# Recurrent layer of a streaming encoder: ScalarE reads the newest unit's projections ahead of the older units' copies, and TensorE awaits the last forget values at the first value product

### What does this kernel compute?

```
z = x @ w_in                       # hq, hf, hi, hg, fq, fk, fv, ffg = split(z)
lf = log(lb + (1 - lb) * sigmoid(hf));  k = (1 - lb) * sigmoid(-hf)
# recurrent heads, in chunks; b = cumsum(lf) within a chunk
A = einsum(exp(b_t - b_s) * q_t, k_s)          # s <= t
o = A @ v + (q * exp(b)) @ S
S = exp(b_last) * S + (k * exp(b_last - b))^T @ v
o = rms_norm(o) * sigmoid(hg)
# forgetting attention; F = cumsum of log_sigmoid(ffg + bias)
p = softmax(q.k / sqrt(128) + F_t - F_s);  o = p @ v
```

### What does the change do?

In ACT's loop over the units `f_exp(h + 1)` (for m = 1) and `q_copy(h + 1)` (for m = 3) are placed ahead of `unit_b(u - 1)` and `unit_c(u - 2)`. `f_log` and `b_steps` stay behind them. On PE the wait for the last tile of the forget values, `fv_sb[4]`, is taken away from in front of the attention and placed in `att_values`, for the first unit, in front of its value product.

```diff
@@ att_values
                 pe.wait_ge(*pT_b[n])
+                if n == 0:
+                    pe.wait_ge(*fv_sb[4])
@@ ahead of attention(0, 20), PE
             pe.wait_ge(*fkt_sb[4])
-            pe.wait_ge(*fv_sb[4])
             pe.wait_ge(*ogT_sb[19])
@@ ACT, loop over the units
+                if h + 1 < HH and m == 1:
+                    f_exp(h + 1)
+                if h + 1 < HH and m == 3:
+                    q_copy(h + 1)
                 if u >= 1:
                     unit_b(u - 1)
                 if u >= 2:
                     unit_c(u - 2)
-                if h + 1 < HH:
-                    if m == 1:
-                        f_exp(h + 1)
-                    elif m == 2:
-                        f_log(h + 1)
-                    elif m == 3:
-                        q_copy(h + 1)
-                        b_steps(h + 1)
+                if h + 1 < HH and m == 2:
+                    f_log(h + 1)
+                if h + 1 < HH and m == 3:
+                    b_steps(h + 1)
```

### What did one profiled run look like?

How to read it: one execution, slowest core, us unless ns; L and a number is a source line. 1 busy time by engine, 2 the same in 40 slices (tenths; PEclk the granted TensorE clock), 3 DMA queues, 4 the chain that set the end, 5 groups by cost and what they waited for, 6 DMA issues and landing times.

```text
span 1183.8 us, 18654 instructions
## 1 busy us (share of the span) xinstructions
PE 1102.9 (93%) x7460; PEld 623.1 (53%) x7466; DVE 566.9 (48%) x1351; ACT 261.2 (22%) x615; POOL 218.3 (18%) x383
## 2 busy tenths in 40 slices
PE   8998999999899988999988999999999987999995
PEld 4656676645674453333334546687785463333341
DVE  3068788810471354654357441350452354564347
ACT  0223445321350010111101222332330010111114
POOL 0015545431200211100124410000000111100132
PEclk9999999999899988999999999999999988999998
DMA  9102503234446166999878232000306257899954
GB/s 370 72 1 98 206 1 143 73 135 168 33 65 249 65 252 231 381 416 405 317 236 300 90 116 71 1 1 32 112 1 236 77 207 267 327 411 418 363 188 150
DMA packets 41976, 215.58 MB, mean 182 GB/s; under 512 B 4504, under 2 KB 6104, under 8 KB 32544
## 3 DMA queue, kind: packets, MB, share of 16 engines
q1 hardware_dynamic: 24288, 152.76, 33.0%
q0 software_dynamic: 17312, 60.80, 16.3%
q10 hardware_dynamic: 288, 0.80, 0.2%
HBM read 181.02 MB, written 33.29 MB: 181 GB/s over the span
## 4 chain that ended last, share of the span: by engine, by line
PE 78%; DVE 8%; DMA 6%; issue 3%; POOL 2%; ACT 2%; SPq 0%; DVEq 0%; POOLq 0%; ACTq 0%
PE pair L1542 13%; PE pair L1146 9%; PE pair L1426 9%; PE pair L1565 7%; PE pair L1267 6%; PE pair L1345 5%; PE pair L1157 4%; PE pair L1390 3%; PE pair L1673 3%; PE pair L1134 2%; PE pair L1528 2%; DMA arena<-x_rows,ints 2%; DMA ring<-in_even_w_in 2%; PE pair L1706 2%; DMA arena<-y_rows,ints 1%
## 5 line engine op out<-in xcount | busy, mean ns | idle before, releaser
L1542 PE MATMUL pair<-ring,arena 128*32 128x512 f32 x608 | 126.7, 592 | 0.0
L1146 PE MATMUL pair<-ring,xT 128*128 128x512 f32 x256 | 111.3, 594 | 0.5 <-DMA ring<-in_even_w_in 0.5
L1267 PE MATMUL pair<-xT,ring 128*128 128x296 f32 x320 | 85.1, 421 | 6.9 <-ACT arena L1790 3.0
L1542 PE MATMUL pair<-arena 128*32 128x512 f32 x640 | 84.6, 592 | 3.8 <-DVE arena L2485 3.8
L918 POOL TENSOR_TENSOR arena<-arena 128x128 f32<-128x128 f32 x140 | 58.6, 452 | 144.4 <-PE pair L1193 77.9
L896 POOL TENSOR_SCALAR small<-small 128x1 f32<-128x1 f32 (+3 forms) x45 | 13.9, 309 | 369.1 <-DVE small L2348 317.0
L1146 PEld LDWEIGHTS pair<-ring,xT 128*128 128x128 f32 x256 | 48.1, 190 | 59.4 <-issue 57.9
L1345 PE MATMUL pair<-arena 128*128 128x264 f32 (+8 forms) x270 | 74.8, 408 | 2.9 <-ACT arena L1780 1.9
L1565 PE MATMUL pair<-ring,arena 128*32 128x512 f32 x368 | 72.5, 595 | 1.8 <-issue 1.3
L1267 PEld LDWEIGHTS pair<-xT,ring 128*128 128x128 f32 x320 | 60.4, 193 | 25.8 <-issue 9.3
L1042 POOL DMA_INDIRECT arena<-x_rows,ints x26 | 25.4, 979 | 245.0 <-PE pair L1528 145.4
(11 more groups left out here) (388 smaller groups left out, 2007.6 us busy)
## 6 DMA issues: line engine op xcount, KB each, us to landing
ring<-in_moe_w_gate_up SPq DMA_DIRECT2D x14, 2048.0 KB, 10.2
arena<-in_moe_w_gate_up SPq DMA_DIRECT2D x12, 2048.0 KB, 11.5
ring<-in_moe_w_down SPq DMA_DIRECT2D x14, 1024.0 KB, 11.2
y_rows<-arena SPq DMA_DIRECT2D x25, 512.0 KB, 9.0
arena<-in_moe_w_down SPq DMA_DIRECT2D x12, 1024.0 KB, 10.0
xT<-in_moe_w_gate_up SPq DMA_DIRECT2D x6, 2048.0 KB, 14.2
ring<-in_even_w_in SPq DMA_DIRECT2D x5, 2048.0 KB, 8.2
y_rows<-xr POOLq DMA_DIRECT2D x13, 512.0 KB, 9.0
```

The costliest lines, as they stand in the source:

```text
L1146: last = pe.matmul(ps[0:P, 0:n], xT[:, k, 128 * i:128 * i + P], w[:, k, :], start=(k == 0), stop=(k == chunks - 1))
L1267: last = pe.matmul(ps[0:w.shape[2], 512 * s:512 * s + n], w[:, k, :], xT[:, k, n * s:n * s + n], start=(k == 0), stop=(k == KD - 1))
L1542: last = pe.matmul(bank[c, :], xgT[:, e % 2, k, c], expert_place(x)[0][:, k, :], start=(k == 0), stop=(k == KD - 1))
```

### What were the times without the change?

| | us |
|---|---|
| median of 3 runs (1191.26 to 1195.98) | 1193.36 |
| the profiled execution | 1185.64 |
| its span, first to last instruction | 1183.8 |
| PE busy in it | 1102.9 (93%) |
| DVE busy | 566.9 (48%) |
| ACT busy | 261.2 (22%) |
| POOL busy | 218.3 (18%) |

### What was predicted before the run?

The prediction took PE, the busiest engine, as the bound, with DVE a close second. Gains of 2.1 + 2.6 + 0 = 4.7 us off the median 1193.36 us gave 1188.7 us, range 1184.5 to 1193.0.

### What happened to the run time?

Faster: a run takes 0.6% less time than it did.

The changed kernel took 1185.86 us (median of 11 runs, 1179.64 to 1188.11), the kernel before 1193.29 us (11 runs, 1189.97 to 1195.98): a ratio of 0.994, 95% interval 0.9921 to 0.9958.

A forecast was written before the change was run, and what follows sets the result against it.

The forecast's parts named there:

- What bounds the kernel: Recurrent heads and attention start: PE is busiest, its three waits for ACT total 7.2 us, and DVE is a close second.
- The forget exponential: Three recurrent heads: moving it ahead of the older unit's copies saves 0.2 + 1.0 + 0.9 = 2.1 us.
- the overlap in head 3: POOL's subtractions start 1.01 us earlier and end before DVE's level products, saving up to 1.08 us; 0.9 taken.
- Head 2 and the clock: Second recurrent head: the 1.01 us wait is gained whether or not PE's clock falls; 1.0 taken, bounds 1.0 and 2.1.
- the first rival: All PE waits vanish, and head 2's half clock with them: 8.3 us gained, 1185.1 us; chance 0.27.
- The query copy: Three recurrent heads: moving it ahead of the older unit's copies saves 1.0, 1.0 and 0.6 us, 2.6 in sum.
- The value wait: Attention start: PE's scores start 1.9 us earlier, but DVE's scaling still ends with POOL's transfer issue; worth 0 us.
- The price without POOL: Attention start: without POOL's transfer issue blocking DVE's first scaling, moving PE's wait for the last values would gain 0.38 us.
- The sum: Whole run: 2.1 + 2.6 + 0 = 4.7 us gained, giving 1188.7 us, 0.39% less; chance 0.50.
- DVE swallowing more: Rival for the recurrent heads: DVE lets only 3.3 us of the gain through, 1190.1 us; chance 0.13.
- The one that ends slower: Rival: at the attention's start half clock falls on PE's chain; 14 us of it would give 1195.7 us; chance 0.07.
- the change does nothing: Rival: ACT reaches the moved copies no earlier because the decay exponential ahead waits for POOL; 1193.4 us, chance 0.03.

The follow-up runs named there:

- the first comparison: The changed kernel against the kernel before, 11 runs each: 1185.86 us against 1193.29 us, ratio 0.994.
- the second: The same changed kernel measured again against the kernel before: 1187.08 us in 12 runs against 1192.52 us in 23, ratio 0.9957.

### Why was the prediction right, and where it was off?

**What bounds the kernel.** Right. The three waits of the earlier trace rows were all that went, and DVE took a part of them back at L1215, as the prediction said. It named the waits there as 0.5 and 0.44 us, to grow by 0.1 to 0.3; instead they stayed near 0.5 and DVE's lateness came up at an earlier product, at L1186 (0.54 to 0.70 us), a line that the prediction did not look at, though 0.62 us stood there in head 1 before.

**The forget exponential**, 2.1 us predicted, 1.40 measured. Head 1 was 0.14 for 0.2, heads 2 and 3 were 0.63 and 0.61 for 1.0 and 0.9. The step that failed is the one on the overlap in head 3: "at 2.70 us ends at 192.5, just as DVE's products start". POOL's subtractions did start earlier, but they did not shrink to 2.70:

```profile
185.54 3.65 POOL L918 TENSOR_TENSOR arena<-arena 128x128 f32<-128x128 f32 x7 [3.78 <-PE pair L1193]
...
187.02 0.87 DVE L2141 TENSOR_TENSOR arena<-rb 128x592 f32<-128x592 f32 x1
187.93 0.59 DVE L2142 TENSOR_SCALAR rb<-rb,small 128x592 f32<-128x592 f32 x1
188.43 1.95 DVE L2164 TENSOR_TENSOR arena<-arena 128x128 f32<-128x128 f32 x7
```

They ran until 189.19, 2.89 us of it beside DVE's gate steps, and took 3.65 us, as long as when most of them lay beside the level products (3.62). I had put POOL's lengthening down to the level products alone. With one gate step less the same subtractions took 3.16 us, so the gate steps have their part in it. The last 0.76 us still lay beside the level products, which took 1.95 us, not 1.51; 2.59 - 1.95 = 0.64 us is what DVE let through, and the 0.61 of head 3 is that. The Trainium skill, "SBUF — State Buffer", section "Who interferes with whom", says that a DVE instruction with two SBUF inputs contends with a GpSimd instruction that reads SBUF. The trace agrees in that both became longer (1.95 us against 1.51, 3.65 against 2.70). The 1.0 us that the prediction worked out by that section did not come, because it looked at one pair of neighbours and not at the next.

**Head 2 and the clock.** The prediction held that the 1.01 us come through "whether or not the clock falls again", and left the clock's own price to the first rival. In the profile the fall and its 1.25 us went, and over ten places of the kernels with the gap it costs some 1.2 us a run, so this belonged in the sum. It is the largest term that the point forecast lacked. Without the fall head 2 behaves like head 3 (0.63); the 2.1 that the prediction gave as the upper bound there is a little above the 0.63 + 1.25 = 1.88 of the two profiles.

**The query copy**, 2.6 predicted, 2.77 measured. Head 1 was 1.15 with the query copy alone, and between the forget exponential alone and the changed kernel heads 1 and 2 are 1.18 and 1.24, not 1.0: the projections start some 0.2 us earlier than the wait was long. Head 3 came back to some 0.3 (1.16 less two waits, 0.28 with the query copy alone), the lower bound of 0.3 to 1.0, where 0.6 was taken. That PE is on DVE's heels two units later was right; that DVE would be late one unit later too, behind POOL's root, was not in the prediction. So 2.77 is near 2.6 because two heads were sized too small and the third too large.

**The value wait**, 0 predicted, 0.01 measured. Right in each step: the scores start at once, PE waits 3.66 us ahead of the transposes, and the scaling ends with POOL's issue. The price without POOL, 0.38 us in the prediction, was 0.25.

**The sum.** 4.7 us without the clock stand against 4.17, and 5.4 with it. Of the 2.8 us between the point forecast and the first measurement, the clock is 1.2, the smaller forget part takes back 0.5, and the remaining 2 lie within the spread of the runs: all 23 runs give 6.1 ± 1.7 us, the first comparison 7.7 and the second 5.6 by their means. The prediction gave a chance of 0.63 to a time within 0.5% of before and 0.33 to a faster one. The first median is a faster one, and the 6.1 us of all runs lie at that bound.

**The rivals.** The first, all waits and the clock, had the clock right and DVE wrong: 8.3 us by it, 5.42 in the profiles. By the first median alone its 1185.1 us were nearer than the 1188.7 of the forecast; it is DVE's waits in the profile, the stretches and the later runs that speak against it. DVE swallowing more (3.3 us) is refuted by 4.17. The one that ends slower, a half clock on PE's chain at the start of the attention, did not happen: the whole attention is 123.45 us, before 123.41. That the change does nothing is refuted by ACT's rows.

### What carries over to other kernels?

A removed wait is worth what the next late engine lets through: find it before the sum is made, at every product behind the wait and not only at the one that waits already, and where two engines slow each other, list all steps that the moved work comes to lie beside. A gap of PE's own can bring a second price, a fall of its clock in a part of the executions, that a single profile shows once or not at all; look for products of one kind that took two different times. And where a change is worth 0.4% in runs that spread by 1%, stretches between the same instructions decide it with far fewer runs than the medians, if the clock granted in them is looked at too.

### What did the runs show of the hardware that was not expected?

From the first product of the output projection to the end, in instructions that no edit touches, the profiles took from 826.4 to 837.8 us. The same 20 us of that stretch (243.48 to 263.48 us behind that product) in three profiles: the first of before, the changed kernel, the second of before.

```profile
600.88:620.88 20.00, 16.13 (x153) 7.42 (x142) 10.20 (x13) 1.40 (x2) 6.91 (x8) 1.00 0.79 259
```

```profile
596.00:616.00 20.00, 14.45 (x136) 5.84 (x129) 5.80 (x7) 1.40 (x2) 5.01 (x6) 0.83 0.79 251
```

```profile
603.26:623.26 20.00, 14.46 (x135) 6.24 (x129) 5.80 (x7) 1.40 (x2) 5.02 (x6) 0.83 0.79 252
```

The first was granted the whole clock here, the other two 0.83 of it, with 136 and 135 products begun where the first has 153; the changed kernel and the kernel before look alike. Added up from that product to the end, the granted clock in the trace is at half for 44.8 us in the first profile of before and for 59.4 us in the changed kernel. Half of the difference is 7.3 us, so the clock accounts for the 7.4 us by which this stretch is longer after the change. Over all 14 profiles the half clock there adds up to 44.8 to 63.5 us; the stretch less half of that is 802.6 to 807.7 us, where the stretch itself spreads over 11.4 us. In the changed kernel half clock comes at about ten places of a run, and how long it lasts at each differs from execution to execution. The mean granted clock of whole runs goes with the time: among the first 11 runs of the changed kernel 0.980 stands beside 1179.64 us and 0.973 beside 1187.95. Why it lasts longer in one execution than in another stays open.
